# Gathering block 0's rows in the output stage and multiplying expert blocks 0 and 1 ahead of the turnings and the row lists

### What is the reference?

```python
x = x + gate1 * ((g_a * y_a + g_b * y_b) @ w_out)      # output stage
h2 = rms_norm(x, norm2) * (1 + scale2) + shift2
x = x + gate2 * hier_moe(h2, w_rg, b_rg, w_re, b_re, w13, w2)

def hier_moe(...):        # 32 experts in 4 groups, top 2 of one group per token
    ...                   # tokens sorted by expert, blocks of MOE_BLOCK = 128 rows
    def expert_block(args):
        xblk, e = args                                  # (128, 1024)
        gt, up = jnp.split(xblk @ w13[e], 2, axis=-1)   # w13[e]: (1024, 512)
        return (jax.nn.silu(gt) * up) @ w2[e]           # w2[e]: (256, 1024)
    yb = lax.map(expert_block, (xb, blk_e)).reshape(P, D)
    out = jax.ops.segment_sum(yb.astype(jnp.float32) * buf_w[:, None], buf_tok, ...)
```

### What does the change do?

GpSimd clears a tile of block 0's rows in the output stage, waits for the stored `h2` and for `row_from`, and issues the gather there. TensorE multiplies block 0 into hidden ahead of block 1's turning, and block 1 ahead of block 2's turning and of the row lists. ScalarE and VectorE run blocks 0 and 1 in a written-out order that fits, with block 1's gate ahead of `keep_lists`, and ScalarE's `weigh_gates` of block 1 behind `keep_turned` of block 1. Blocks from 2 on keep their code.

```diff
--- before.py
+++ after.py
@@ -2515,7 +2515,7 @@
         ps_own = s.ps("ps_own_rows", [P, 512])
         own_ids, ranks = ps_own[:, 0:2 * E], ps_own[:, 256:256 + E]
...
-            ..., "counted", "placed")}
+            ..., "counted", "placed", "rows_cleared")}
         w_loaded = consts["w_out_in"]
         x_loaded = [s.sem(f"out_x_loaded{b}") for b in range(2)]
         rows_loaded = [s.sem(f"out_rows{q}") for q in range(2)]
@@ -2579,6 +2579,14 @@
             pool.dma_start(w_r[:], dram["w_router"][:, :, :]).then_inc(m["router_in"], 16)
             pool.dma_start(consts["tables"][:], dram["tables"][:, :]).then_inc(m["tables_in"], 16)
             pool.dma_start(b_r[:], dram["b_router"][:].partition_broadcast(P)).then_inc(m["router_in"], 16)
+            nc.gpsimd.memset(consts["xb_first"][:], 0.0).then_inc(m["rows_cleared"], 1)
+            pool.wait_ge(m["rows_cleared"], 1)
+            for b in range(2):
+                pool.wait_ge(h2_stored[b], 16 * (TT // 2))
+            pool.wait_ge(m["placed"], 1)
+            pool.indirect_dma_start(out=consts["xb_first"][:], out_offset=None, in_=dram["h2"],
+                                    in_offset=bass.IndirectOffsetOnAxis(ap=consts["row_from"][:, 0:1].bitcast(U32), axis=0),
+                                    bounds_check=TOK - 1, oob_is_err=False).then_inc(consts["first_rows_in"], 16)
 
         @block.tensor
         def _(pe):
@@ -2856,7 +2864,7 @@
         row_w_now = s.sb("row_weights_now", [P, 2, 2])
         no_row = s.sb("no_row", [P, 1])
         w2 = consts["w2_tile"]
-        xb = s.sb("xb", [P, 2, D])
+        xb = [consts["xb_first"][:], s.sb("xb_second", [P, D])[:]]
         th = s.sb("gate_tanh", [P, D_EXPERT])
         hid = s.sb("hidden", [P, D_EXPERT])
         hid_t = s.sb("hidden_turned", [P, 2, F2, P])
@@ -2895,6 +2903,7 @@
                                             "y_full", "y_kept", "gates_in", "row_weights", "part_weighed", "weighed", "row_gated")}
         pair = lambda n: [s.sem(f"moe_{n}{b}") for b in range(2)]
         x_in, from_ready, to_ready, stored, weights_ready = (pair(n) for n in ("x_in", "from_ready", "to_ready", "stored", "weights_ready"))
+        x_in[0] = consts["first_rows_in"]
         w13_in, w2_in = consts["w13_in"], consts["w2_in"]
         block = ctx.enter_context(nc.Block())
         FIRST_SPLIT = 3
@@ -2979,11 +2988,11 @@
 
         @block.gpsimd
         def _(pool):
-            pool.wait_ge(m["cleared"], 2)
+            pool.wait_ge(m["cleared"], 1)
             rows_at = lambda offset: bass.IndirectOffsetOnAxis(ap=offset.bitcast(U32), axis=0)
 
             def gather(b, offset):
-                pool.indirect_dma_start(out=xb[:, b], out_offset=None, in_=dram["h2"], in_offset=rows_at(offset),
+                pool.indirect_dma_start(out=xb[b], out_offset=None, in_=dram["h2"], in_offset=rows_at(offset),
                                         bounds_check=TOK - 1, oob_is_err=False).then_inc(x_in[b], 16)
 
             def scatter(b, offset):
@@ -3007,7 +3016,8 @@
                         pool.wait_ge(m["turned"], t - 1)
                     if t == OWN:
                         pool.wait_ge(m["ids"], 1)
-                    gather(t % 2, row_from[:, expert_of(t):expert_of(t) + 1])
+                    if t >= 1:
+                        gather(t % 2, row_from[:, expert_of(t):expert_of(t) + 1])
                 if t == 1:
                     for q in range(2):
                         line = (GATE2 * 2 + q) * DF
@@ -3071,7 +3081,7 @@
                 elif t >= 4:
                     pe.wait_ge(m["y_kept"], t - 3)
                 for k in range(DF):
-                    mm = nc.tensor.transpose(ps_xy[b][:, k // 4, P * (k % 4):P * (k % 4) + P], xb[:, b, P * k:P * k + P], consts["ident"][:])
+                    mm = nc.tensor.transpose(ps_xy[b][:, k // 4, P * (k % 4):P * (k % 4) + P], xb[b][:, P * k:P * k + P], consts["ident"][:])
                 mm.then_inc(m["turned"], 1)
 
             def into_hidden(t, b):
@@ -3118,11 +3128,14 @@
             turn(0, 0)
             for t in range(STATIC):
                 b = t % 2
+                if t < 2:
+                    into_hidden(t, b)
                 if t + 1 < STATIC:
                     turn(t + 1, 1 - b)
                 if t == 1:
                     row_lists()
-                into_hidden(t, b)
+                if t >= 2:
+                    into_hidden(t, b)
                 if t >= 1:
                     out_of_hidden(t - 1, 1 - b, 3 if t + 1 < STATIC else 1)
                 turn_hidden(t)
@@ -3193,7 +3206,17 @@
                 nc.scalar.activation(row_gate[:, b], gates[:, 1], ACT.Identity, scale=w[1]).then_inc(m["weighed"], 1)
 
             rows_high(0, 0)
-            for t in range(STATIC):
+            gate(0, 0)
+            rows_high(1, 1)
+            keep_turned(0, 0)
+            gate(1, 1)
+            rows_high(2, 0)
+            weigh_gates(0, 0)
+            keep_turned(1, 1)
+            weigh_gates(1, 1)
+            act.wait_ge(m["y_full"], 1)
+            act.dma_start(w2[0][:], dram["w2"][expert_of(2)]).then_inc(w2_in[0], 16)
+            for t in range(2, STATIC):
                 b = t % 2
                 if t + 1 < STATIC:
                     rows_high(t + 1, 1 - b)
@@ -3204,7 +3227,7 @@
                     weights_high(t + 1, 1 - b, 1)
                 weigh_gates(t, b)
                 keep_turned(t, b)
-                if 2 <= t + 1 < OWN:
+                if t + 1 < OWN:
                     act.wait_ge(m["y_full"], t)
                     act.dma_start(w2[1 - b][:], dram["w2"][expert_of(t + 1)]).then_inc(w2_in[1 - b], 16)
 
@@ -3231,8 +3254,7 @@
         def _(dve):
             V = nc.vector
             do = Chain(dve, m["own"])
-            for b in range(2):
-                V.memset(xb[:, b], 0.0).then_inc(m["cleared"], 1)
+            V.memset(xb[1], 0.0).then_inc(m["cleared"], 1)
             counts = own["counts"]
             each = lambda x: x.unsqueeze(1).unsqueeze(1).to_broadcast([P, TOP, T, E])
             flat = lambda x: x.rearrange("p (k t) -> p k t", k=TOP)
@@ -3320,9 +3342,10 @@
 
             block_rows(0)
             rows_low(0, 0)
+            gate(0, 0)
             rows_low(1, 1)
-            gate(0, 0)
             block_rows(1)
+            gate(1, 1)
             keep_lists()
             for t in range(STATIC):
                 b = t % 2
@@ -3330,7 +3353,7 @@
                     rows_low(t + 1, 1 - b)
                     if split(t + 1, 1 - b):
                         weights_low(t + 1, 1 - b, 0)
-                if t >= 1:
+                if t >= 2:
                     gate(t, b)
                 if t + 1 < STATIC and split(t + 1, 1 - b):
                     weights_low(t + 1, 1 - b, 1)
@@ -3393,6 +3416,8 @@
         consts["row_from"] = s.sb("row_from", [P, BLOCKS], I32)
         consts["w2_tile"].append(s.sb("w2_tile1", [P, D_EXPERT // P, D]))
         consts["w2_in"] = [s.sem(f"moe_w2_in{b}") for b in range(2)]
+        consts["xb_first"] = s.sb("xb_first", [P, D])
+        consts["first_rows_in"] = s.sem("moe_first_rows_in")
         output_and_router(nc, dram, consts, merged, logits)
         weight = s.sb("weight", [P, TOP, TT])
         route_and_experts(nc, dram, consts, merged, logits, weight)
```

More of the change, by code:

```diff
@@ L2517, in output_and_router @@
         m = {n: s.sem("out_" + n) for n in ("router_in", "norm_in", "own", "gain2", "hi_ready", "staged", "full", "scaled", "x1_ready", "squared", "sqrt_in",
-                                            "sqrt", "inverse", "h2_scaled", "h2_ready", "t_full", "t_copied", "r_full", "r_done", "w_hi_ready", "w_split", "tables_in", "before", "hots", "ranked", "own_hot", "own_full", "counted", "placed")}
+                                            "sqrt", "inverse", "h2_scaled", "h2_ready", "t_full", "t_copied", "r_full", "r_done", "w_hi_ready", "w_split", "tables_in", "before", "hots", "ranked", "own_hot", "own_full", "counted", "placed", "rows_cleared")}
         w_loaded = consts["w_out_in"]
```

### Where does the old version spend its time?

How to read it: one execution, slowest core, us unless ns; L and a number is a source line. 1 busy time by engine, 2 the same in 40 slices (tenths; PEclk the granted TensorE clock), 3 DMA queues, 4 the chain that set the end, 5 groups by cost and what they waited for, 6 DMA issues and landing times. The chain is left out here.

```text
span 2571.5 us, 53565 instructions
## 1 busy us (share of the span) xinstructions
PE 2368.7 (92%) x22387; PEld 1887.6 (73%) x22387; DVE 1672.3 (65%) x2471; ACT 1103.7 (43%) x1933; POOL 781.9 (30%) x511
## 2 busy tenths in 40 slices
PE   4999999999997999999989899998999997999896
PEld 2777777788886888888878766666777885677664
DVE  4744568975663565666567567666886887677664
ACT  3311133344432555556455455555122221577664
POOL 2222244554451445435313300001210000345453
PEclk8999999999998998899999899999999997999998
DMA  7234334434434232332044431102756446899995
GB/s 307 98 129 146 126 125 139 150 132 151 148 142 170 56 102 70 88 98 77 20 149 116 118 86 33 31 23 77 255 175 230 164 138 228 304 347 336 340 350 156
DMA packets 191072, 394.06 MB, mean 153 GB/s; under 512 B 39856, under 2 KB 105168, under 8 KB 181872
## 3 DMA queue, kind: packets, MB, share of 16 engines
q1 hardware_dynamic: 164336, 291.12, 34.3%
q10 hardware_dynamic: 13536, 62.92, 6.1%
q0 software_dynamic: 12960, 36.59, 5.1%
HBM read 294.57 MB, written 106.48 MB: 156 GB/s over the span
## 5 line engine op out<-in xcount | busy, mean ns | idle before, releaser
L99 PE MATMUL ps_in<-h_t_low,w_in_high 128*128 128x512 f32 x960 | 381.2, 397 | 0.0
L100 PE MATMUL ps_in<-h_t_high,w_in_low 128*128 128x512 f32 x960 | 374.2, 390 | 0.0
L101 PE MATMUL ps_in<-h_t_high,w_in_high 128*128 128x512 f32 x960 | 373.9, 389 | 0.0
L99 PEld LDWEIGHTS ps_in<-h_t_low,w_in_high 128*128 128x128 f32 x960 | 180.2, 188 | 47.7 <-issue 9.3
L1269 POOL TENSOR_TENSOR wkv_levels<-wkv_nt,level_mask 128x1024 f32<-128x1024 f32 x60 | 140.5, 2359 | 238.5 <-ACT wkv_nt L1214 238.5
L101 PEld LDWEIGHTS ps_in<-h_t_high,w_in_high 128*128 128x128 f32 x960 | 180.2, 188 | 38.0
L100 PEld LDWEIGHTS ps_in<-h_t_high,w_in_low 128*128 128x128 f32 x960 | 180.4, 188 | 34.9
L508 ACT COPY p_row<-ps_in 128x512 f32<-128x512 f32 x72 | 42.1, 589 | 288.3 <-PE ps_in L101 250.6
L330 POOL CAST w_in_high<-w_in_tile 128x1024 fp32r<-128x1024 f32 x40 | 47.3, 1182 | 342.7 <-PE ps_in L101 341.2
L3002 POOL TENSOR_TENSOR row_gate<-row_gate,latents_then_v 128x1024 f32<-128x1024 f32 x34 | 82.3, 2421 | 174.4 <-ACT row_gate L3193 174.4
L2243 POOL TENSOR_TENSOR fin_y<-fin_y 128x1024 f32<-128x1024 f32 x6 | 16.4, 2725 | 362.1 <-DMA fin_y<-wkv_y 362.1
(11 more groups left out here) (432 smaller groups left out, 6270.0 us busy)
## 6 DMA issues: line engine op xcount, KB each, us to landing
merged_t<-in_w SPq DMA_DIRECT2D x36, 1024.0 KB, 35.0
w_now<-in_w SPq DMA_DIRECT2D x30, 1024.0 KB, 37.1
w_tile<-in_w ACTq DMA_DIRECT2D x30, 1024.0 KB, 8.7
wkv_in<-front_area SPq DMA_DIRECT2D x24, 1024.0 KB, 5.1
w_in_tile<-in_w_in SPq DMA_DIRECT2D x40, 512.0 KB, 3.7
front_area<-in_w_ada SPq DMA_DIRECT2D x8, 2048.0 KB, 9.3
p_t<-p_mixed ACTq DMA_DIRECT2D x24, 512.0 KB, 3.3
gates<-p_mixed ACTq DMA_DIRECT2D x16, 768.0 KB, 4.0
```

Of the source, the lines that this page charges most:

```text
L99: nc.tensor.matmul(out, w[0], x[1], start=start, stop=False)
L100: nc.tensor.matmul(out, w[1], x[0], start=False, stop=False)
L101: return nc.tensor.matmul(out, w[0], x[0], start=False, stop=stop)
```

### What were the times without the change?

| What | Value |
| --- | --- |
| Median of 3 runs | 2572.93 us (2569.58 to 2577.2) |
| Profiled execution | 2573.25 us, its span 2571.5 us, mean granted clock 0.969 |
| TensorE busy | 2368.7 us (92%) |
| VectorE busy | 1672.3 us (65%) |
| ScalarE busy | 1103.7 us (43%) |
| GpSimd busy | 781.9 us (30%) |
| 2300 to 2400 us | DMA share 0.99, 331 GB/s, TensorE busy 97.67 us |
| 2400 to 2480 us | DMA share 1.00, 347 GB/s, TensorE busy 72.09 us |
| DMA issues `merged_t<-in_w` and `w_now<-in_w` | 1024 KB each, 35.0 and 37.1 us to landing (median) |

### What was predicted before the run?

The prediction took the experts from about 2210 to 2520 us to be bound by weight loads; 0.5 us for block 9's later request minus 1 us of backlog gave about -0.5 us, so 2572.5 us, range 2567 to 2579 us.

### Did it help?

The edit hardly moved the run time (+0.33%).

The changed kernel takes 2582.1 us (median of 13 runs), the kernel before 2574.18 us beside it. The medians differ by 7.9 us; the ratio is 1.0033 with a 95% interval of 1.0018 to 1.0047, so it is slower by about 8.5 us (4.6 to 12.1).

A forecast was written before the change was run, and what follows sets the result against it.

The forecast's parts named there:

- From about 2210 us the stage is bound by the loads, the DMA full while TensorE has gaps.: Stage of experts, about 2210 to 2520 us: weight loads bound it, DMA share near 1.00, so only idle DMA time pays.
- Block 8's request comes about 13 us earlier.: Request for block 8's 2 MB of weights, at 2206.34 us before: expected about 13 us earlier, as block 1 ends near 2193.
- Block 0's product takes about 7.05 us.: Block 0's 16 matmuls into hidden: expected to take about 7.05 us, as block 1's do, and not 9.08.
- The rival way to a slower end: Clock low through blocks 0 and 1, 9 us and more added ahead of lists: 2582 us; slower by over 0.3% had 0.12.
- The idle time moves behind block 8's load and doesn't vanish.: DMA idle time from 2200 to 2206 us: expected to move behind block 8's load and not to vanish.
- Block 9's request comes about 0.5 us later than before.: Request for block 9's weights, from block 2's product behind the row lists and block 0's product out of hidden: 0.5 us later.
- Block 0's product out of hidden, forecast about 0.4 us later: Block 0's product out of hidden, behind the row lists: expected to start still near 2207.5 us, the lists ending at 2200.
- The backlog that the DMA had at that request can be gained, 0 to 2 us.: DMA backlog at block 9's request: put at 0 to 2 us from a 0.98 share at 2215 to 2220 us, counted as -1.

### Why was the prediction wrong?

The forecast was 2572.5 us, no measurable change, with 2567 to 2579 us as the range. The kernel took 2582.1 us beside 2574.18 us of the kernel before, slower by 0.33% (0.18% to 0.47%).

**The main cause** is that block 1's product stands ahead of the row lists. Everything that the loads wait for goes through those lists: lists, then VectorE's `keep_lists`, then block 0's product out of hidden, then block 2's product, then the request for block 9's weights, from which on the DMA is full until near the end (from 2240 to 2520 us a share of 0.99 to 1.04). Before the change, block 1's 7 us ran on TensorE while VectorE did `keep_lists`. With the change they run ahead of the lists, and TensorE stands idle for 7.71 us during `keep_lists`.

Single executions differ in when the stage begins, so the profiles are compared from VectorE's cast that writes `row_from`, the last input of the first gather. With block 1 alone put back behind the lists, and all else of the change kept, the request came 51.94 us behind the cast and not 60.27, and the end 404.58 us behind that cast and not 415.09. Before the change the end came at 407.54. So the rest of the change brings about 3 us, and block 1's place takes 10.5. VectorE had the rows for the lists ready at much the same point, 21.96 us into the stage with the change and 22.63 us with block 1 put back, but the lists ended 30.90 and 25.67 us into it: they waited for their turn on TensorE. These are single profiles, one of each kernel. The whole times, 2569.18 us with block 1 put back against 2575.09 us of the kernel before beside it, give a ratio of 0.9981 (0.9959 to 1.0003), which shows that the loss is gone and doesn't yet show a gain. The profiles agree with the whole times in each kernel: against before, the end came 7.55 us later behind the cast with the change, 6.03 later with its gather alone put back, 0.52 earlier with its order alone put back, 4.32 later with unread products in the idle gap and 2.96 earlier with block 1 alone put back, and each lies within the interval of that kernel's whole times.

Those 10.5 us are, from the two profiles: 5.2 us by which block 0's product out of hidden starts later in the stage (38.62 us against 33.40), 2.96 us because that product runs at low clock, 0.16 us at the stage's end, and 2.18 us behind the request.

Point by point:

- *From about 2210 us the stage is bound by the loads, the DMA full while TensorE has gaps.* Right for the DMA, not for TensorE: behind block 9's request it was busy in all of the next 150 us, before the change and with it, and had gaps only in the 50 us after that (46.30 and 45.90 us busy). In those 150 us TensorE is as full as the DMA, and the premise doesn't hold there.
- *Block 8's request comes about 13 us earlier.* Right in kind: it came 24.78 us into the stage and not 40.36, or 10.6 us earlier counted from the cast.
- *Block 0's product takes about 7.05 us.* Right: both first products took 7.13 us, at a granted clock of 1.00, where block 0's took 9.08 before. The rival way to a slower end, at 2582 us, had the clock low in these two products, and there it did not come. That the kernel took 2582.1 us all the same is a coincidence: the low clock came in another product, for 2.96 us, and the rest of the loss came from elsewhere.
- *The idle time moves behind block 8's load and doesn't vanish.* Right: the DMA share was 0.39, 0.13 and 0.23 in the three stretches from 2206 to 2220 us.
- *Block 9's request comes about 0.5 us later than before.* This step failed; it came 5.41 us later behind the cast. Three terms add up to this. The end of the output stage was left out of the sum: with the gather issued in it, the stage of experts began 6.97 us behind the cast and not 2.02 (+4.95; with the gather alone put back 2.23). Block 0's product out of hidden, forecast about 0.4 us later, started 2.49 us earlier in the stage (38.62 us into it and not 41.11), since block 0 was turned 6.30 us into it and not 11.39. And that product took 6.63 us and not 3.67 (+2.96), because the forecast did not see what the gap in front of it would do to the clock. The sum is 4.95 - 2.49 + 2.96 = 5.42 us. The forecast weighed block 1's place ahead of the lists against the kernel before alone, where block 0's earlier start covers it; but with block 1 behind the lists the product starts 33.40 us into the stage, 7.71 us earlier than before, and at full clock.
- *The backlog that the DMA had at that request can be gained, 0 to 2 us.* This failed as well: from the request to the end the changed kernel took 354.82 us and the one before 352.68. The kernels with block 1 ahead of the lists took 354.3 to 355.0 us, those with it behind 351.7 to 352.7. So in these six profiles the stretch goes with block 1's place. The loss lies in its beginning: in the first 10 us behind the request the DMA moved 3.0 to 3.1 MB in the three kernels with block 1 ahead and 3.8 to 3.9 MB in the other three; at 331 GB/s, the rate from 2300 to 2400 us before the change, the missing 0.75 MB would take an estimated 2.3 us. Which transfers are missing there was not isolated.

The gather's new place decided little. It held the stage's end by about 4.7 us and brought block 0's product out of hidden forward in the stage by about as much (4.28 us): with the order put back and the gather left in the output stage, the request came 55.29 us behind the cast, against 54.86 before, and the kernel took 1.0012 times the time before (0.9992 to 1.0031). Whether the stage's end waits for the gather's landing or for GpSimd's own work on it was not tried apart.

The clock's part was shown by itself: with the changed order kept and ten unread products run in the gap, block 0's product out of hidden took 3.67 us again and the request came 57.60 us behind the cast. In the changed kernel the clock was granted at 0.50, its level of 1.2 GHz, from 2210 to 2215 us, after TensorE had stood idle. The Trainium skill, in "TensorE: Matmul & The Clock Gate", section "HAM oscillation — how this bites in real kernels", describes the same thing for waits on DMA: after a gap the next matmuls start at the low clock. The trace agrees, with a wait on VectorE as the cause and 2.96 us as its price.

### What carries over to other kernels?

When a serial chain over several engines sets the next request, independent work belongs into the waits of that chain, not ahead of it: the same 7 us of block 1 cost nothing beside `keep_lists` and held back block 9's request when they stood in front of the lists. One request brought forward need not help: block 8's came 10.6 us earlier, block 9's behind it 5.41 us later, and the kernel was slower. Before a transfer is moved across the end of a stage, add up what the stage's end will wait for.

### What was not expected of the hardware?

A gather of 128 rows issued as the last work of a stage took 4.2 to 4.4 us to land, at a DMA share of 0.00 when it was issued, and moved the start of the next stage from 2.0 to 2.2 us behind the cast of `row_from` (without it) to 6.7 to 7.0 us (with it). In "DMA: Bandwidth & Descriptors", section "Anatomy of one DMA — SWDGE (gpsimd) path", the Trainium skill gives 2.0 us and the bytes at 436 GB/s for a DMA of GpSimd; for this gather's 0.5 MB that would be an estimate of 3.2 us, and the measured 4.2 to 4.4 us decide.

Eight matmuls that took 3.67 us took 6.63 us behind an idle gap of 7.71 us, with a granted clock of 0.55 over the product.
